# Cached key pages loaded earlier, and sort steps and weight conversions placed anew, in a decoder step on one core

**Trace summary.** The page is one execution under the profiler, slowest core; times in us unless marked ns, Lnnn a source line. Parts: engine busy times, 40 slices in busy tenths (PEclk is TensorE's granted clock), DMA queues, the critical chain, the costliest instruction groups (busy, mean ns, idle before and its releaser), DMA issues.

```text
span 968.8 us, 18921 instructions
## 1 busy us (share of the span) xinstructions
PE 956.1 (99%) x6440; PEld 835.0 (86%) x6440; DVE 768.4 (79%) x1789; ACT 560.1 (58%) x1100; POOL 444.7 (46%) x331
## 2 busy tenths in 40 slices
PE   7999999999999999999999999999999999999998
PEld 2448889899999999999999998888888888888887
DVE  3589956289999768999999967767888878888873
ACT  0145266354456479999999966644555554555552
POOL 3664574067688877777777760011121111232210
PEclk9999999999999999999999999999999999999999
DMA  9655659478666654455544565898889979889873
GB/s 339 149 174 176 195 178 365 159 287 304 219 178 192 176 170 157 153 158 160 162 155 153 155 215 193 265 355 271 289 297 315 305 264 301 288 305 321 301 250 101
DMA packets 74628, 221.53 MB, mean 229 GB/s; under 512 B 11399, under 2 KB 22783, under 8 KB 74150
## 3 DMA queue, kind: packets, MB, share of 16 engines
q1 hardware_dynamic: 59660, 178.60, 55.3%
q0 software_dynamic: 12992, 40.87, 13.6%
q10 hardware_dynamic: 1890, 0.93, 0.5%
HBM read 217.41 MB, written 3.14 MB: 228 GB/s over the span
## 4 chain that ended last, share of the span: by engine, by line
PE 95%; DMA 2%; ACT 1%; issue 0%; DVE 0%; SPq 0%; ACTq 0%
PE psum L1124 35%; PE psum L1063 22%; PE psum L1064 12%; PE psum L607 6%; PE psum L1075 3%; PE psum L1059 3%; PE psum L876 3%; PE psum L792 1%; PE psum L824 1%; PE psum L877 1%; DMA w_raw<-expert_ut 1%; PE psum L585 1%; PE psum L623 1%; DMA w_raw<-expert_v 1%; PE psum L891 1%; PE psum L1010 1%
## 5 line engine op out<-in xcount | busy, mean ns | idle before, releaser
L1638 POOL TENSOR_TENSOR w_lo<-w_raw,w_hi 128x1024 fp32r<-128x1024 f32 x116 | 279.3, 2412 | 121.4 <-ACT w_hi L1171 121.1
L1063 PE MATMUL psum<-h_split,w_hi 128*128 128x256 f32 x1792 | 327.0, 284 | 1.6 <-ACT w_hi L1171 1.2
L1064 PE MATMUL psum<-h_split,w_lo 128*128 128x256 f32 x1024 | 289.4, 283 | 0.0
L1063 PEld LDWEIGHTS psum<-h_split,w_hi 128*128 128x128 f32 x1792 | 279.2, 192 | 3.0 <-ACT w_hi L1171 1.6
L1171 ACT ACTIVATE w_hi<-w_raw 128x1024 fp32r<-128x1024 f32 x214 | 224.9, 1051 | 45.2 <-DMA w_raw<-expert_ut 30.7
L1064 PEld LDWEIGHTS psum<-h_split,w_lo 128*128 128x128 f32 x1024 | 196.1, 191 | 0.0
L2161 DVE TENSOR_TENSOR w_lo<-w_raw,w_hi 128x1024 fp32r<-128x1024 f32 x98 | 120.5, 1230 | 52.8 <-ACT w_hi L1171 52.5
L1124 PE MATMUL psum<-w_hi,ag_hi 128*128 128x512 f32 x512 | 158.2, 390 | 0.5 <-ACT ag_hi L1171 0.5
L1124 PE MATMUL psum<-w_hi,ag_lo 128*128 128x512 f32 x512 | 158.0, 389 | 0.0
L1171 ACT ACTIVATE ag_hi<-store 128x256 fp32r<-128x256 f32 x128 | 53.2, 417 | 150.8 <-PE psum L1124 150.8
L1124 PEld LDWEIGHTS psum<-w_hi,ag_hi 128*128 128x128 f32 x512 | 95.8, 188 | 20.7 <-ACT w_hi L1171 0.9
(11 more groups left out here) (346 smaller groups left out, 1480.7 us busy)
## 6 DMA issues: line engine op xcount, KB each, us to landing
w_raw<-expert_ut SPq DMA_DIRECT2D x128, 512.0 KB, 3.5
w_raw<-expert_v SPq DMA_DIRECT2D x86, 512.0 KB, 5.0
raw_more<-expert_v SPq DMA_DIRECT2D x42, 512.0 KB
w_slice<-w_pq_cols SPq DMA_DIRECT2D x32, 512.0 KB, 4.8
w_most<-w_in_blocks SPq DMA_DIRECT2D x8, 699.0 KB, 10.3
w_slice<-w_o_half SPq DMA_DIRECT2D x8, 512.0 KB, 4.3
v_cache<-cache_v POOLq DMA_DIRECT2D x64, 64.0 KB, 3.3
w_o_sb<-w_o_half SPq DMA_DIRECT2D x8, 512.0 KB, 5.6
```

The lines of the kernel that those rows point to most:

```text
L1063: pe.matmul(out, w_hi[:, s, c, :], h_split[:, c, a], start=(c == 0 and a == 0), stop=False)
L1064: mm = pe.matmul(out, w_lo[:, s, c, :], h_split[:, c, 0], start=False, stop=(c == KC - 1), skip_group_check=wide)
L1638: pool.tensor_tensor(w_lo[:, s], w_raw[:, s], w_hi[:, s].bitcast(F32), ALU.subtract).then_inc(S["w_lo_ready"], 1)
```

**Old kernel.**

| what | before |
| --- | --- |
| median of 3 runs (lowest to highest) | 969.79 us (969.63 to 970.46) |
| time of the profiled execution, its span | 970.46 us, 968.8 us |
| busy: TensorE, VectorE, ScalarE, GpSimd | 956.1, 768.4, 560.1, 444.7 us |
| TensorE's longest waits | 6.4 us (first weights), 1.2 us (`w_hi`, near 250 us), 0.5 us |
| granted TensorE clock | 1.00 |
| first read of the late loads | 76.92 us (VectorE, the causal mask) |
| wait of VectorE before that read | none shown |

**Computes.**

```python
h = rms_norm(x, norm1_g)
u, q, k, v, iq, ik, iw = project(h, pos, w_in, q_norm_g, k_norm_g)
ya, pool_state = pool_mix(u, pool_prefix, pos0, w_pool, pool_scale)   # windows 2, 4, 8, 16
yb = attend(q, k, v, iq, ik, iw)      # an indexer picks 64 (prompt) or 256 (sample) keys per query
x = x + jnp.concatenate([ya, yb], axis=-1) @ w_o
x = x + peer(rms_norm(x, norm2_g), w_pq, sub_keys, expert_u, expert_v)
...
def peer(h, w_pq, sub_keys, expert_u, expert_v):
    q = (hf @ w_pq).reshape(N, PEER_HEADS, 2, PEER_HALF)
    s = jnp.einsum('nhcd,hckd->nhck', q, sub_keys)
    sv, si = lax.top_k(s, PEER_TOPK)
    ...                                # top 16 of the 256 sums, softmax: experts et, weights gt
    a = jax.nn.gelu(jnp.einsum('td,ted->te', xt, expert_u[et]), approximate=False)
    return jnp.einsum('te,ted->td', gt * a, expert_v[et])
```

**Change tried.** Eight more pages of cached keys are loaded by SyncE and eight fewer by GpSimd; the first eight of SyncE's go ahead of the late loads, and none is left between the blocks of w_o. ScalarE runs `high_q(r)` ahead of `copy_q(r - 3)`, for r up to 10. VectorE runs one sort step fewer before the first selection, and the three steps that stood between `norm_p(0)` and `max_p(1)` now come before `norm_p(0)`, with one more.

```diff
--- before.py
+++ after.py
@@ -358,7 +358,7 @@
     FRONT = 16
     SPAN = (P, SEQ)
     W_IK = (28, 16, 20)
-    K_SP = 36
+    K_SP = 44
     K_POOL = DB * NPG - K_SP
     UNITS = ((0, 2), (0, 3), (0, 1), (1, 2), (1, 3), (1, 1), (0, 0), (1, 0))
     CHUNKS = (0, 2, 4, 6, 1, 3, 5, 7)
@@ -480,22 +480,20 @@
             def k_loads(first, n):
                 page_loads(sp, first, cache_kt, kT[:].rearrange("p b k -> p (b k)"), PAGE, S["k_in"], n)
 
+            sp.wait_ge(S["idx_g_done"], 2)
+            k_loads(0, 8)
             sp.wait_ge(S["zp_done"], 6)
             for dst, src in late_loads:
                 sp.dma_start(dst, src).then_inc(S["late_in"], 16)
             for q in range(0, EARLY):
                 load_slice(q)
-            sp.wait_ge(S["idx_g_done"], 2)
-            k_loads(0, 20)
+            k_loads(8, 24)
             sp.wait_ge(S["zp_done"], 8)
             sp.wait_ge(S["idx_summed"], 2)
             for q in range(EARLY, 4):
                 load_slice(q)
-            k_loads(20, 12)
-            load_slice(4)
-            load_slice(5)
             k_loads(32, K_SP - 32)
-            for q in range(6, 12):
+            for q in range(4, 12):
                 load_slice(q)
             sp.wait_ge(S["zp_copied"], 8)
             sp.wait_ge(S["rope_done"], 3)
@@ -1358,19 +1356,19 @@
             copy_log(0)
             copy_log(1)
             for r in range(3, 7):
+                high_q(r)
                 copy_q(r - 3)
-                high_q(r)
+            high_q(7)
             copy_q(4)
             act.wait_ge(S["rows_out"], 16 * (9 + 1 + DB))
             rs_copy(act, copy, 0)
-            high_q(7)
+            high_q(8)
             copy_q(5)
-            high_q(8)
             sample_exp(0)
+            high_q(9)
             copy_q(6)
-            high_q(9)
+            high_q(10)
             copy_q(7)
-            high_q(10)
             sample_exp(1)
             copy_q(8)
             rs_copy(act, copy, 1)
@@ -1901,13 +1899,12 @@
 
             done = [0]
             assert QK == 1 << STAGES and KSEL_S == QK and len(HALVES) % 2 == 0
-            sort(19)
+            sort(18)
             select_p(0)
             sort(4)
             select_p(1)
-            sort(2)
+            sort(6)
             norm_p(0)
-            sort(3)
             max_p(1)
             sort(4)
             norm_p(1)
```

**Effect.** Slower: a run takes 0.52% more time than it did.

The changed kernel took 975.75 us (median of 9 runs, 972.28 to 977.29); the kernel before took 969.75 us in the same rounds (968.61 to 971.32). The ratio is 1.0052, with a 95% interval of 1.0040 to 1.0065: about 5 us slower (these medians lie 6.0 us apart), against 970.8 us forecast in a range of 969.4 to 972.2.

The account below looks back on a forecast made before the run. TensorE was taken to bound the kernel, busy 956.1 of 968.8 us. 969.8 + 0.6 (sort steps) + 0.45 (first query copy) gave about 970.9 us; the forecast was 970.8 us, range 969.4 to 972.2.

Parts of the forecast that it names:

- The earlier pages buy nothing, and moving eight of them shortens an engine off the path: K page loads, GpSimd to SyncE: no TensorE wait before the sample logits comes from pages, so no gain was counted.
- The sort steps cost TensorE 0.6 us: Prompt softmax: first normalisation ends near 98.9 to 99.4 instead of 97.50; TensorE waits 0.2 to 0.7 us, taken as 0.6.
- The conversion ahead of the copy costs 0.45 us: First query copy on ScalarE: a 1.08 us weight conversion ahead of it delays the product with the keys, losing 0.45 us.
- Later rounds cover conversion and copy: Query copies after the first: a TensorE product of 2.9 us covers conversion and copy, so no further loss.
- Slower if copies queued behind conversions sit out late slices, 974 us: ScalarE's query copies: 1 us lost in each of four rounds gives about 974 us; slower by over 0.2% had chance 0.14.

**Why the prediction was wrong.**

**The main cause** is the order of SyncE's queue. A page of cached keys holds that queue for about 1 us (32 pages in a row took 32.19 us), and the change put 32 pages instead of 20 ahead of the blocks 1 to 3 of w_o (the weights of the prompt's output projection), eight of them ahead of the causal mask too, and all 44 instead of 32 ahead of the block 4. The blocks 1 to 3 were issued at 98.56 us instead of 85.36 us. With the loads of the change alone, the kernel took 1.0047 times as long as the kernel before, nearly as much as the whole change with 1.0052; the whole change with the old order of the queue put back, at the same 44 pages on SyncE, was at 1.0020; 44 pages in the old order without the rest were at 1.0002. So it is the order and not the count.

**"The earlier pages buy nothing, and moving eight of them shortens an engine off the path": the step that failed.** Nothing in the traces speaks against the first half: TensorE did not wait for the pages before, and eight pages moved from GpSimd to SyncE in the old order changed no time (1.0002). But from this the sum put the loads at nothing: it looked at who waits for the pages, and not at what stands behind them in the queue that issues them. The timeline of that queue before shows the price, 20 pages in 19.50 us, and that the blocks followed at 85.36 us and were wanted at 99.2 us. Twelve pages more ahead of them use up 12 us of that time, and a block needs about 4 us to land. The missing term measured 4.6 us with the loads alone (0.47% of 970.7; the medians lie 3.6 us apart). The trace of that run accounts for 2.2 us of it, 0.42 for the selection that the late mask moved back and 1.78 for the block 1; where the rest arises stays open. The Trainium skill, "DMA: Bandwidth & Descriptors", section "Issuing engines are not separate DMA queues", says of the time that a sequencer needs to initiate a DMA that it is "usually small relative to the DMA itself". The trace differs for these transfers of 64 KB: about 1 us in the queue, beside a median of 2.1 us from issue to landing.

**"The sort steps cost TensorE 0.6 us": the wait was right, its working was not.** With them alone TensorE waited 0.69 us for the first normalisation, and the time rose by a ratio of 1.0011. The prediction moved the normalisation by three steps less 0.2 us, 1.4 us; it moved by 1.91 us, from 96.81 to 98.72. Four steps more, not three, stand between the second selection and the normalisation, and the step taken from ahead of the first selection brought the second only 0.21 us forward: 2.12 less 0.21 us. That the 0.6 us taken came near was in part luck. In the whole change the same wait was 1.53 us, because VectorE first stood 2.62 us for the late mask. A part of it covered the wait for the block 1 of w_o, which was 0.33 us there and 1.78 us with the loads alone. The losses of the three parts alone (0.47% for the loads, 0.11% for the sort steps, 0.12% for the copies) add up to more than that of the whole (0.52%), but by no more than their intervals allow.

**"The conversion ahead of the copy costs 0.45 us": right for the first copy.** Alone, the first product with the keys waited 0.76 us, and the old wait of 0.36 us right behind it went, so 0.4 us remain by the trace. "Later rounds cover conversion and copy" missed once: in the profile of the whole change the seventh of these copies out of PSUM stood behind a conversion whose weight slice came late, and TensorE waited 0.87 us. Neither run with the new copies but the old queue showed this second wait. The time of the copies alone, a ratio of 1.0012 with an interval of 0.9997 to 1.0027, cannot be told from no loss.

**"Slower if copies queued behind conversions sit out late slices, 974 us": near in time, wrong in cause.** One round did lose 0.87 us in this way, and not four. The queue that held urgent work back was mainly SyncE's, 40 us earlier.

**Open.** With 32 pages ahead of the blocks 1 to 3, putting the late loads ahead of all pages gave no gain (975.32 us, against 974.3 us with eight pages ahead of them). No order was tried in which the pages come earlier and the blocks keep their place.

A part of the loss goes with TensorE's clock. Of 19 executions of the changed kernel, nine had a mean granted clock of 0.997 or 0.998 and took 976.0 us on average; the seven at 1.000 took 973.9 us, still about 4 us more than the kernel before. Six of the nine behind the median of 975.75 us are of the first kind. Of 44 executions of the kernel before, in the rounds of the other runs, none was below 0.999. With the loads alone, in either order, five of 11 executions had the lower clock; the four kernels with the old order of the queue and other parts of the change had it in three of 44. No trace of a kernel with the late blocks shows where the clock fell, and that the late blocks cause it is not shown.

**What to carry to other kernels.**

Loads that are moved ahead in a queue move everything behind them back: price each by what it holds the issuing engine, from that queue's own timeline, and look up when each transfer behind it is wanted. An engine that does no arithmetic can still set the end: here SyncE issued three weight blocks 13.2 us later, and TensorE waited for them. And where two delays end in the same stretch of work, taking one away can gain nothing: without the wait for the late mask, TensorE waited 2.82 us for the late blocks instead of 0.42 and 1.78 us.

**What was not expected of the hardware.**

Issuing was far dearer than one issue looks. An issue of a page was 0.34 us in SyncE's queue, but four of them with their register loads took 3.97 us; GpSimd needed about the same, 4.23 us a pass (66.87 to 71.10 us before), so it was no slower a place for them. Also, one group of the first products on TensorE, which the change does not touch, lasted between 3.71 and 4.85 us in the eight profiles: differences below 1 us in a single profile say nothing here.

A wait can also cost more than its length. In the profile with the sort steps alone TensorE stood 1.94 us near 250 us, in the expert products, and about 0.7 us after it went on, its granted clock fell from 1.00 (2.4 GHz) to 0.50 (1.2 GHz) for over 3 us. A pair of products took 0.63 instead of 0.40 us; groups of three products followed each other every 0.64 instead of 0.36 us, and five of them make about 1.4 us lost. TensorE's timeline there, and the stretch of 253 to 256 us (length, busy time of PE, PEld, DVE, ACT, POOL, clock, DMA share, GB/s):

```profile
252.07 0.47 PE L1063 MATMUL psum<-h_split,w_hi 128*128 128x256 f32 x2 [1.94 <-issue]
...
253.53 0.63 PE L1063 MATMUL psum<-h_split,w_hi 128*128 128x256 f32 x2
```

```profile
253.00:256.00 3.00, 3.00 (x16) 3.00 (x16) 2.93 (x12) 1.22 (x2) 2.43 (x2) 0.50 0.04 15
```

The profile of the whole change with the old order of the queue shows the same after a wait of 1.98 us. In the other six profiles the wait there was 0.50 to 1.54 us, the longest with the whole change, and the clock stayed at 1.00.
